# A decoder layer on one core: the opening's modulation in seven column chunks instead of five

### What is the reference?

```python
c_act = jax.nn.silu(c)
mod = (c_act @ w_ada[l] + b_ada[l])[:, None, :]
sh1, sc1, g1, sh2, sc2, g2 = jnp.split(mod, N_MOD, axis=-1)
h = x * (1.0 + sc1) + sh1
...
proj = h @ w_in
q, k, v, z, xbc, dt_raw = jnp.split(proj, [OFF_Q, OFF_K, OFF_V, OFF_Z, OFF_XBC], axis=-1)
```

### What does the change do?

Seven chunks of 1, 1, 2, 2, 4, 4 and 2 row tiles take the place of five of 2, 2, 4, 4 and 4. x comes in four pieces instead of three, each behind the first column block of its chunk instead of behind the second. The order of the 32 units, of the parts and of the sums follows the new widths. As the first two chunks have one row tile each, units 0 to 3 take their w_in rows from pieces 0, 1, 0, 1 (`raw_of`). The angles stand after unit 8 instead of 1 on VectorE, and their sine after unit 10 instead of 3 on ScalarE. Some semaphores are merged.

```diff
-WIDTHS = (2, 2, 4, 4, 4)
+WIDTHS = (1, 1, 2, 2, 4, 4, 2)
...
-PARTS_AFTER = {0: ((1, 0),), 1: ((1, 1),), 6: ((2, 0),), 7: ((2, 1),), 9: ((3, 0),), 11: ((3, 1),), 17: ((4, 0),), 19: ((4, 1),)}
-X_PARTS = ((0, KS[2][0]), (KS[2][0], KS[3][0]), (KS[3][0], KT))
-SUMS_AFTER = {1: 1, 7: 2, 12: 3, 20: 4}
+PARTS_AFTER = {0: ((1, 0), (1, 1)), 3: ((2, 0), (2, 1)), 6: ((3, 0),), 7: ((3, 1),), 10: ((4, 0),), 11: ((4, 1),), 17: ((5, 0),), 19: ((5, 1),),
+               23: ((6, 0),), 24: ((6, 1),)}
+X_WITH = (0, 1, 3, 5)
+X_PARTS = tuple((KS[c][0], KS[end][-1] + 1) for c, end in zip(X_WITH, (0, 2, 4, 6)))
+SUMS_AFTER = {1: 1, 3: 2, 7: 3, 11: 4, 19: 5, 25: 6}
...
-LAST = {27: 4, 31: 3, 47: 5, ...
+LAST = {29: 4, 31: 3, 47: 5, ...
...
+def raw_of(n):
+    return {1: (1, 0), 2: (0, 1)}.get(n, (n // 2, n % 2))
...
-                    if m == 1 and c < len(X_PARTS):
-                        first, end = X_PARTS[c]
-                        sp.dma_start(h_cols[:, first:end, :], x_cols[:, first:end, :]).then_inc(x_loaded[c], 16)
+                    if m == 0 and c in X_WITH:
+                        first, end = X_PARTS[X_WITH.index(c)]
+                        sp.dma_start(h_cols[:, first:end, :], x_cols[:, first:end, :]).then_inc(x_loaded[X_WITH.index(c)], 16)
...
-                n, raw, full = 2 * p, win_raw[p % WINB], win_full[p % WINB]
+                n, raw, full = 2 * p - (p == 1), win_raw[p % WINB], win_full[p % WINB]
...
-                    pool.wait_ge(win_split, 2 * (p - WINB) + 2)
+                    pool.wait_ge(win_split, max(n for n in range(2 * WINB + UNITS) if raw_of(n)[0] == p - WINB) + 1)
...
-                if n == 3:
-                    act.wait_ge(ang_ready, 1)
+                if n == 10:
+                    act.wait_ge(trig_steps, 1)
...
-                if n == 1:
+                if n == 8:
                     angles()
```

More of the change, by code:

```diff
@@ L134 @@
 LEFT, Q0, XB, Z0, OUT, OUT2 = 32, 48, 80, 96, 128, 160
-LAST = {27: 4, 31: 3, 47: 5, **{n: 4 for n in range(Q0 + KT - 1, OUT, KT)}, **{n: 4 for n in range(OUT + 7, UNITS, 8)}}
+LAST = {29: 4, 31: 3, 47: 5, **{n: 4 for n in range(Q0 + KT - 1, OUT, KT)}, **{n: 4 for n in range(OUT + 7, UNITS, 8)}}
 TAKEN, LOG1, ATT, SSD, SEG = 81, 85, 87, 121, 124
 STEPS = 4 * TB
+def raw_of(n):
+    return {1: (1, 0), 2: (0, 1)}.get(n, (n // 2, n % 2))
 def used(n):
@@ L563, in decoder_layer @@
         c_made = sem("c_made")
-        ang_ready = sem("ang_ready")
-        trig_ready = sem("trig_ready")
+        trig_steps = sem("trig_steps")
         mod_sum = sem("mod_sum")
@@ L575, in decoder_layer @@
         names = (
-            "dt_in dt_log a_exp k_roped kt_ps kt_ready q_roped qt_ps q_ready lg_done lg_read mx_ready exp_done pt_ps pt_ready "
+            "dt_in dt_log k_roped kt_ps kt_ready q_roped qt_ps q_ready lg_done lg_read mx_ready exp_done pt_ps pt_ready "
             "pv_done att_out yt_ps yt_high yt_low cum_ps cum_ready ssd_exp xs_ps xs_ready xb_silu bc_ps bc_ready xw_ready seg_ps "
             "seg_exp m_ready y_ps state_new y_summed y_gated ss_ready y_rows yn_ps yn_read yn_high yn_low z_silu row_ps "
-            "row_ready wt_used mix_copied mix_read x1_loaded ln1_loaded key_loaded h2_ready h2t_ps h2t_ready h2t_upper ln1_turned q_ps q8_ready sc_ps sc_ready "
+            "row_ready wt_used mix_copied mix_read x1_loaded ln1_loaded h2_ready h2t_ps h2t_ready h2t_upper ln1_turned q_ps q8_ready sc_ps sc_ready "
             "sc_used pair_sub pair_exp topk_done row_used idx_copied dots_done gelu_done x1_moved h2_high h2_split parts_read "
@@ L584, in decoder_layer @@
         )
-        (dt_in, dt_log, a_exp, k_roped, kt_ps, kt_ready, q_roped, qt_ps, q_ready, lg_done, lg_read, mx_ready, exp_done, pt_ps,
+        (dt_in, dt_log, k_roped, kt_ps, kt_ready, q_roped, qt_ps, q_ready, lg_done, lg_read, mx_ready, exp_done, pt_ps,
          pt_ready, pv_done, att_out, yt_ps, yt_high, yt_low, cum_ps, cum_ready, ssd_exp, xs_ps, xs_ready, xb_silu, bc_ps,
          bc_ready, xw_ready, seg_ps, seg_exp, m_ready, y_ps, state_new, y_summed, y_gated, ss_ready, y_rows, yn_ps, yn_read, yn_high,
-         yn_low, z_silu, row_ps, row_ready, wt_used, mix_copied, mix_read, x1_loaded, ln1_loaded, key_loaded, h2_ready,
+         yn_low, z_silu, row_ps, row_ready, wt_used, mix_copied, mix_read, x1_loaded, ln1_loaded, h2_ready,
          h2t_ps, h2t_ready, h2t_upper, ln1_turned, q_ps, q8_ready, sc_ps, sc_ready, sc_used, pair_sub, pair_exp, topk_done, row_used, idx_copied,
@@ L644, in _ @@
             sp.dma_start(x1, x_rows.rearrange("(b p) d -> p b d", p=P)).then_inc(x1_loaded, 16)
-            sp.dma_start(key_t, keys[:, :]).then_inc(key_loaded, 16)
+            sp.dma_start(key_t, keys[:, :]).then_inc(x1_loaded, 16)
             for n in range(2 * KT, 3 * KT + 4):
@@ L856, in high @@
             def high(n):
-                p, j = n // 2, n % 2
+                p, j = raw_of(n)
                 if j == 0:
@@ L960, in beside @@
                     nc.scalar.activation(dt_abs[:, :, :], dt_abs[:, :, :], ACT.Ln, bias=1.0).then_inc(dt_log, 1)
-                    nc.scalar.activation(a_neg[:, :], a_neg[:, :], ACT.Exp).then_inc(a_exp, 1)
+                    nc.scalar.activation(a_neg[:, :], a_neg[:, :], ACT.Exp).then_inc(dt_log, 1)
                 if n in (64, 65):
@@ L1041, in _ @@
                 high(n + 2)
-                if n == 3:
-                    act.wait_ge(ang_ready, 1)
+                if n == 10:
+                    act.wait_ge(trig_steps, 1)
                     nc.scalar.activation(trig[:, :, :, :].rearrange("p a b c -> p (a b c)"),
-                                         ang[:, :, :, :].rearrange("p a b c -> p (a b c)"), ACT.Sin).then_inc(trig_ready, 1)
+                                         ang[:, :, :, :].rearrange("p a b c -> p (a b c)"), ACT.Sin).then_inc(trig_steps, 1)
                 if n in LAST:
@@ L1256, in angles @@
                 both = ang[:, :, :, :].rearrange("p a b c -> p (a b c)")
-                nc.vector.tensor_scalar(both, both, 3.1415925, -3.1415925, ALU.min, ALU.max).then_inc(ang_ready, 1)
+                nc.vector.tensor_scalar(both, both, 3.1415925, -3.1415925, ALU.min, ALU.max).then_inc(trig_steps, 1)
             def chunk_h(c):
@@ L1266, in chunk_h @@
                 dve.wait_ge(mod_ready, c + 1)
-                dve.wait_ge(x_loaded[max(i for i, (first, _) in enumerate(X_PARTS) if first <= KS[c][0])], 16)
+                dve.wait_ge(x_loaded[max(i for i, at in enumerate(X_WITH) if at <= c)], 16)
                 for k in KS[c]:
@@ L1287, in low @@
                 for cols in pieces:
-                    ins = nc.vector.tensor_tensor(win_parts[:, n % WINB, 1, cols], win_raw[n // 2 % WINB][:, n % 2, cols],
+                    p, j = raw_of(n)
+                    ins = nc.vector.tensor_tensor(win_parts[:, n % WINB, 1, cols], win_raw[p % WINB][:, j, cols],
                                                   win_parts[:, n % WINB, 0, cols].bitcast(F32), ALU.subtract)
@@ L1481, in beside @@
                     own(nc.vector.scalar_tensor_tensor(dt_all[:, :, :], dt_all[:, :, :], 0.0, dt_abs[:, :, :], ALU.max, ALU.add))
-                    dve.wait_ge(a_exp, 1)
+                    dve.wait_ge(dt_log, 2)
                     own(nc.vector.scalar_tensor_tensor(da_all[:, :, :], over(a_neg[:, :], 1, TB), -1.0, dt_all[:, :, :],
@@ L1488, in beside @@
                 if n == 53:
-                    dve.wait_ge(trig_ready, 1)
+                    dve.wait_ge(trig_steps, 2)
                     heads = kvdt[:, :, 0:KV * HD].rearrange("p b (a d) -> p b a d", d=HD)
@@ L1559, in beside @@
                 if n == OUT:
-                    dve.wait_ge(x1_loaded, 16)
+                    dve.wait_ge(x1_loaded, 32)
                 if n == TURNED + 1:
@@ L2259, in _ @@
                     ins.then_inc(q_used, 1)
-            pe.wait_ge(key_loaded, 16)
+            pe.wait_ge(x1_loaded, 32)
             pe.wait_ge(q8_ready, PH)
```

### What did one profiled run look like?

One profiled execution on the slowest core, in us unless ns is written; L12 is line 12 of the kernel. 1 busy time (PEld: TensorE's weight loads), 2 busy tenths in 40 slices (PEclk: granted clock), 3 DMA queues, 4 the chain that ended last, 5 costly groups with the idle time before them and its releaser, 6 DMA issues.

```text
span 3216.6 us, 44152 instructions
## 1 busy us (share of the span) xinstructions
PE 3084.1 (96%) x16144; PEld 2677.8 (83%) x16144; DVE 2477.7 (77%) x3478; ACT 1086.9 (34%) x1670; POOL 1035.8 (32%) x734
## 2 busy tenths in 40 slices
PE   6999999999899999999999999999999999999996
PEld 4778887666689999987777899899999989999994
DVE  2397655645879999968878777888888888888858
ACT  1323545432443433332222233323232332323332
POOL 0110000000036463533232233445555454555400
PEclk9999999999899999999999999999999999999998
DMA  9786114474244545559888788888999889998853
GB/s 363 287 306 223 60 60 158 157 264 181 73 160 147 188 160 190 185 193 311 288 285 282 265 275 302 299 320 307 337 333 336 323 315 341 326 337 311 306 188 142
DMA packets 277726, 795.09 MB, mean 247 GB/s; under 512 B 118272, under 2 KB 138960, under 8 KB 230864
## 3 DMA queue, kind: packets, MB, share of 16 engines
q1 hardware_dynamic: 218816, 465.73, 43.4%
q0 software_dynamic: 50560, 317.87, 25.9%
q10 hardware_dynamic: 8208, 9.56, 0.8%
HBM read 750.07 MB, written 43.02 MB: 247 GB/s over the span
## 4 chain that ended last, share of the span: by engine, by line
PE 70%; DVE 20%; DMA 5%; issue 3%; ACT 2%; SPq 1%; POOL 0%; DVEq 0%; POOLq 0%; ACTq 0%
PE ps L2280 25%; PE ps L2351 25%; PE ps L2001 12%; DVE arena L1738 4%; PE ps L2254 2%; DVE arena L1735 2%; DMA arena<-in_w_ada 1%; DVE arena L1763 1%; DVE split L1848 1%; DVE arena L1301 1%; DMA below_parts<-in_v_tab 1%; PE ps L2025 1%; DMA arena<-in_u_tab,arena 1%; PE ps L1960 1%; PE ps L2060 1%
## 5 line engine op out<-in xcount | busy, mean ns | idle before, releaser
L2351 PE MATMUL ps<-split,w_parts 128*128 128x512 f32 x4536 | 1054.5, 392 | 26.0 <-DVE split L1848 25.9
L2351 PEld LDWEIGHTS ps<-split,w_parts 128*128 128x128 f32 x4536 | 848.4, 188 | 221.7 <-DVE split L1848 24.8
L2280 PE MATMUL ps<-h_parts,split 128*128 128x384 f32 x5376 | 948.7, 335 | 1.7 <-DVE split L1848 1.3
L2280 PEld LDWEIGHTS ps<-h_parts,split 128*128 128x128 f32 x5376 | 934.0, 188 | 6.8 <-DVE split L1848 3.0
L1161 ACT ACTIVATE split<-below_parts 128x1024 fp32r<-128x1024 f32 x414 | 439.6, 1062 | 1202.8 <-PE ps L2351 657.7
L1848 DVE TENSOR_TENSOR split<-below_parts,split 128x1024 fp32r<-128x1024 f32 x414 | 506.5, 1223 | 266.8 <-ACT split L1161 262.1
L815 POOL COPY arena<-arena 128x1 uint32 x256 | 213.4, 834 | 694.4 <-DVE arena L1787 391.8
L1768 DVE CUSTOM_DVE_ANT_0 arena<-arena 128x2048 f32<-128x2048 f32 x128 | 292.9, 2289 | 28.3 <-DMA arena<-in_u_tab,arena 28.2
L1787 DVE SCALAR_TENSOR_TENSOR arena<-arena 128x2048 f32<-128x2048 f32 x128 | 300.5, 2348 | 4.4 <-DVE arena L1779 2.2
L818 POOL DMA_INDIRECT arena<-in_v_tab,arena x128 | 267.0, 2086 | 104.4 <-POOL arena L815 103.1
L1288 DVE TENSOR_TENSOR win_parts<-arena,win_parts 128x512 fp32r<-128x512 f32 (+2 forms) x208 | 128.4, 629 | 205.0 <-ACT win_parts L869 195.5
(11 more groups left out here) (290 smaller groups left out, 3312.8 us busy)
## 6 DMA issues: line engine op xcount, KB each, us to landing
below_parts<-in_u_units SPq DMA_DIRECT2D x256, 512.0 KB, 3.6
below_parts<-in_v_tab SPq DMA_DIRECT2D x256, 512.0 KB
arena<-in_w_ada SPq DMA_DIRECT2D x96, 1024.0 KB, 7.3
arena<-in_w_slices POOLq DMA_DIRECT2D x56, 512.0 KB, 4.7
gates_by_expert<-arena SPq DMA_DIRECT2D x24, 1024.0 KB, 4.7
below_parts<-gates_by_expert SPq DMA_DIRECT2D x32, 768.0 KB
arena<-in_w_out POOLq DMA_DIRECT2D x32, 512.0 KB, 5.3
acts_ahead<-arena ACTq DMA_DIRECT2D x48, 192.0 KB, 2.1
```

Of the source, the lines that this page charges most:

```text
L2280: ins = nc.tensor.matmul(ps[:, 6 + b, 0:DT], lhs[:, cols], h2_parts[:, rhs, k, :], start=k == 0 and n == 0, stop=k == KT - 1 and n == 2)
L2351: ins = nc.tensor.matmul(ps[:, g.bank_of(half, m) + b, :], w_parts[:, buf, lhs, i, m * P:(m + 1) * P], rhs[:, b * 512:(b + 1) * 512], star ...
```

### How long did it take before?

| what | value |
|---|---|
| median of 3 runs | 3214.2 us (3210.31 to 3218.29) |
| span of the profiled execution | 3216.6 us |
| TensorE matmul busy (PE) | 3084.1 us, 96% |
| VectorE busy (DVE) | 2477.7 us, 77% |
| ScalarE busy (ACT) | 1086.9 us, 34% |
| HBM traffic over the span | 247 GB/s |

### What did the forecast say?

The opening was taken as bound by DMA until 67 us and the matmul engine from 76. Chunk 4's start at 88 to 91, 67.2 us left and exposed sums gave an end at 155 to 162; with 1 us gain, 3213 us (3201 to 3224).

### Did it help?

Change in run time: +0.41%.

The changed kernel takes 3226.8 us, the median of 6 runs (3222.05 to 3230.28), against 3215.7 us for the kernel before in the same comparison (3209.37 to 3218.61). The ratio is 1.0041, with a 95% interval of 1.0029 to 1.0053: slower by 9 to 17 us. The profiled executions span 3228.5 and 3216.6 us; the first was the slowest of its six.

What follows compares the result with a forecast made beforehand.

Steps and rivals of the forecast that it cites:

- The earlier start is worth only what remains later: Opening: first product moves from 28.8 us to about 21, worth only what remains once the matmul engine is saturated.
- Chunk 4's last tile lands at about 82 us, its units start at 88 to 91: Opening: 5.8 MB ahead at 397 GB/s take 14.5 us; last part, sums and h chain then perhaps 6, before 9.0.
- 67.2 us of work are left from there: Opening, from chunk 4's units: 80.7 us before, less 9.9 us of products already done; wide parts shrink from 14.3 to 10.7.
- Chunk 5's sums may expose up to 4 us: Opening: chunk 5's sums stand behind chunk 4's last unit and may expose up to 4 us.
- Better packing early may take a few more off, so 1 us of gain: Opening end, 155 to 162 us against 157: better early packing may take a few off; 1 us of gain taken.
- The strongest way to the other side: narrow rows slower, chunk 4 later, chunk 5 exposed, 3223 us: Opening: 512-byte rows land slower, chunk 4 4 us later, exposed sums 4 more; slower by over 0.3% had 0.13.
- The change acts only on the opening: Whole kernel: only the opening, ending at about 157 us, is affected; from there the wait chain runs through the next stage.
- The angles cost nothing: Opening: the moved angles are a short side chain and cost nothing either way.

### Why was the prediction wrong?

It said 3213 us, 3201 to 3224, no change the likeliest; measured were 3226.8 us, 0.41% slower. The main cause is a wait that the new order of TensorE's work does not cover: the sums of chunk 5 stand behind the last unit of chunk 4, so TensorE has no product left to run while ScalarE and VectorE turn the sums into h, and then starts again at the lower clock. Moving chunk 5's parts and sums alone a few units up ended the opening at 160.3 us instead of 165.0 (157.1 before the change), and brought the kernel to 0.11% above the kernel before (interval -0.01 to 0.22%). The same move in a kernel whose weights moved in long rows took 4.75 us off the opening as well. The sums of the chunks ahead stand in the same way, so that behind the first product waits for h rose from 2.9 to 12.7 us and TensorE idles 16.3 us instead of 8.7. But that the early ones cost time is not shown: with two of them taken away, waits for weights came in their place.

- *The earlier start is worth only what remains later.* Right, and stronger than said. The first product came at 23.2 us, predicted about 21, and the last of its two weight tiles, landing at 17.4 us, held it back, not the small loads (16.3 us). Of 5.6 us of head start 4.7 were preparation that only moved behind the first product.
- *Chunk 4's last tile lands at about 82 us, its units start at 88 to 91.* The tile landed at 84.1, and the units started at 92.8. The rate was mis-sized: in the first 60 us the kernel moved 333 GB/s with its narrow rows, 352 before, the DMA engines full both times. From the landing to the units 8.6 us passed (9.0 for the wide chunk before), not the 6 hoped for. The reason given, that TensorE waits for delivery there, was half right: the last part of chunk 4 started at 83.65 us without any idle time put down to weights, as TensorE's own waits had made it just as late. With chunks 1 and 3 moved up, which takes two of those away, waits for weights rose by 4.8 us in their place in the profiled execution; with the weights in long rows, which came early, the waits for h stayed.
- *67.2 us of work are left from there.* Right: with chunk 5's sums moved ahead, 67.7 us lay between the start of chunk 4's units (92.62) and the end of the opening.
- *Chunk 5's sums may expose up to 4 us.* They did, and more: 0.7 us for the row copy and 2.9 for h, and the products behind them ran at the lower clock for a while (13.05 us for 48, 11.14 with the wait mostly covered). The stretch from chunk 4's units to the end of the opening took 72.2 us, 5.0 more than the 67.2 of work, and 4.5 of that went when chunk 5 was moved ahead.
- *Better packing early may take a few more off, so 1 us of gain.* This is the step that failed: the wait behind chunk 5's sums, which the prediction had named, was set off against a gain that had no row behind it. The terms gave an opening that ends between 155 and 162 us, mostly later than 157, and the credit pulled the forecast below that; the opening ended at 165.0. The early chunks packed worse: they added three waits for h of 2.3 us each, ahead of the products at 36, 49 and 68 us, where the kernel before waited for no h until 76 us. The two terms above also went past their upper ends: chunk 4's units by 1.8 us, what chunk 5's sums expose by 1 us.
- *The strongest way to the other side: narrow rows slower, chunk 4 later, chunk 5 exposed, 3223 us.* Much of that came: chunk 4's tile landed 2 us later than forecast, and chunk 5's sums cost 4.5; the rest of the 4 us that were missing to 3226.8 lies behind the opening.
- *The change acts only on the opening.* The work behind it is the same, the time was not: the stage behind the opening took 673.2 us instead of 665.5 in the profiled executions, at a granted clock of 0.96 instead of 0.97, and 3.7 us of that came back later. This term was put at nothing. The two kernels with chunk 5 moved (with narrow rows and with long ones) took 667.6 and 665.2 us there, their partners with chunk 5 in its place 673.2 and 673.7; the kernel with chunks 1 and 3 moved took 670.4, that with only the small start kept 662.5, that with the old chunks 665.6. Nor is it one odd execution: the mean granted clock of the whole kernel was 0.981 to 0.983 in all six executions of the changed kernel and 0.983 to 0.988 in 30 of the kernel before. Why the clock falls in other places when the opening ends elsewhere is open, so about 4 of the 12 us between the profiled executions are seen but not explained.
- *The angles cost nothing.* Right, as far as the runs can tell: with the old chunks and the angles still eight units later the ratio was 0.9998 (0.9984 to 1.0011).

What of the loss is left with chunk 5 moved, about 3 us of opening, fits the slower delivery: with the two one-tile chunks kept and wide chunks behind them the opening ended at 161.4 us, as TensorE waited twice for weights, 3.6 us in all, up to a tile that landed at 98.7 us instead of 95.1. That these 3 us are delivery alone was not shown: the kernel meant for it, with contiguous weight tiles, starved its small loads (they landed at 34.8 us instead of 16.3), and no run moved chunk 4's own sums, behind which TensorE still waits 2.9 us for h.

### What carries over to other kernels?

A pipeline cut into more chunks has more hand-overs, and each can cost its full latency where the fixed order of an engine leaves it nothing to run in between: place the producer of the next chunk some units ahead of the end of this one, and look for waits that repeat once per chunk. Count a head start net of the work that only moves behind it. And when a transfer gets faster, look at what shares its DMA engines: a tiny load that everything waits for can become the limit.

### What did the runs show of the hardware?

- Rows of 512 bytes moved slower than long ones with the DMA engines full: in the first 21 us of the opening the same pieces in the same order brought 281 GB/s with rows of 512 bytes and 1 KB (DMA share 0.95), 352 with 8 KB per partition (0.91). The Trainium skill's "DMA: Bandwidth & Descriptors", section Specifications, gives 512 bytes as the smallest transfer at line rate. Here the measurement says otherwise: with rows of that size and of twice that size the opening was a fifth below what longer rows reached.
- Small loads landed later beside large ones in long rows, although they have a queue of their own: with 8 KB per partition on SyncE's queue the last of the nine small loads (8 KB) took 27.8 us from issue to landing, with the narrow rows 9.5. The Trainium skill's "DMA: Bandwidth & Descriptors", section Queues, rings and completion order, says that a DMA engine takes turns between its queues by whole packets; the trace fits that, as the queue with the small loads was delayed where the other moved longer pieces. It does not show it alone: in that kernel the large loads were also issued earlier (the eighth weight tile at 6.0 us instead of 26.9).
- The clock after a wait: the 48 products behind chunk 5's sums took 13.05 us where TensorE had stood for h, and 11.14 us where unit 19's products had run up to 0.7 us before.
